# Weight loads of pieces two to four in the first stage: without a hold on the piece ahead, issued behind the first reciprocal roots in GpSimd's order

## The chip, the cores and the metric

The kernel runs on all 8 cores of one Trainium2 chip, each core on its own eighth of the batch (4096 tokens), with no exchange between cores. The metric is the device time in microseconds of the slowest core. Before the change it is 2673.89 us, the median of the runs shown.

## The reference

A trunk of two layers over x of 16 x 2048 x 1024, in float32:

```python
def reference(x, ...):
    h = x
    for i in range(2):
        if i == 0:
            h = h + conv_mixers(rms_norm(h, ev_norm_g), ev_w_in, ..., ev_w_out)
        else:
            h = h + chunked_spatial_gating(rms_norm(h, od_norm_g), od_w_in, ..., od_w_out)
        h = h + squared_relu_mlp(rms_norm(h, mlp_norm_g[i]), mlp_w1[i], mlp_w2[i])
    return rms_norm(h, final_norm_g)

def rms_norm(x, g):
    return x * lax.rsqrt(jnp.mean(x * x, axis=-1, keepdims=True) + 1e-6) * g

def conv_mixers(h, w_in, ...):           # the first stage of the kernel
    a_val, a_gate, b_gate, c_gate, b_val = split(h @ w_in)      # 5 x 512 columns
    a = silu(layer_norm(causal_depthwise_conv(a_val * sigmoid(a_gate), conv_a_w) + conv_a_b))
    b = b_gate * causal_depthwise_conv(c_gate * b_val, conv_b_w)
    return concatenate([a, b]) @ w_out
```

## The kernel before

**Tiling.** A core takes its 4096 tokens in four macro-tiles of 1024, and each macro-tile in eight tiles of 128 tokens. Per macro-tile four stages follow one another: `mixer0` (the convolution layer), an MLP, `mixer1` (the spatial gating), an MLP. The running sum `h` of a macro-tile stays in SBUF.

**The weight ring.** The weights pass through SBUF as 61 pieces per macro-tile, in the order in which they are used. Up to four slots of 8 KB per partition (seven in some stages) hold them. `issue_one` (line 385) issues the load of the next piece if a slot is free; `release` gives a slot back and issues what then fits. In the first pass a piece comes from the float32 weights and is cast on the way, by a DMA that GpSimd issues (line 409); used pieces are written back to a cache in DRAM by ACT's queue (line 426), and later passes load from there. The first five pieces are the five 512-column parts of `ev_w_in`. "Piece one" below is index 0 in the code, "pieces two to four" are the indices 1 to 3. Piece one is issued near the start of the program (line 475). Parts (m, s) of the gated conv input use piece one for m = 0, 1 and piece two for m = 2, 3; pieces three and four serve the second half of the stage.

**Order.** Each engine executes its instructions in the order in which the program text emits them, and a wait stops everything behind it on that engine. Waits are derived from the tiles that an operation reads and writes: what is listed in `reads` of an operation is waited for, whether or not the operation uses it. `issue_one` has a parameter `gate`, a list of such keys, which becomes the `reads` of the DMA.

**The first stage's start.** SP issues eight loads of x (line 469, one for each tile of 128 tokens, 512 KB each). Before `mixer0` of the first macro-tile, lines 1334 and 1335 issue pieces two to four: piece two with the keys of x's tile 6 as its gate, piece three with those of piece two, piece four with those of piece three. Then `mixer0` calls `norm_to_xnT`, which for tiles 0 to 3 emits, and for tiles 4 to 7 puts on a list that is worked off between the first matmul groups:

- the sum of squares (`stat_tb`, line 558, on ACT),
- the reciprocal root (`rstd`, lines 625 and 438, two instructions on GpSimd),
- the scaling of the tile (`xn_op`, on ACT at line 573 for even tiles, on DVE at line 579 for odd ones),
- the transposes (line 605, PE) and the copy to `xnT` with the gain (line 617, DVE).

The sum and root of tile t + 1 are emitted ahead of the scaling of tile t, so the first four tiles emit five roots. Behind them come the groups of eight matmuls (`fm_group`, line 765) with a sigmoid (line 1022) and a product (line 1023), the turn of the product through DRAM (`a_send`, lines 1031 and 1034, on SP: a send to `scr_a`, then a read into `A4`), the building of the conv's weights on DVE (`gen_cw`, line 499) and the convolution as matmuls (line 1045).

Of the kernel before, what the change touches and what calls it, by code (L numbers as in the profile page):

```python
# [20 lines left out]
LOW = 4  # L21
# [197 lines left out]
def build_program(n_mt=4):  # L219
# [22 lines left out]
    with contextlib.ExitStack() as es:  # L242
# [100 lines left out]
        where = {}  # L343
# [6 lines left out]
        def blocks(i):  # L350
            return pieces[i][0][:2] == "w1"

        def plain(i):
            return blocks(i) and pieces[i][1] == 0 and pieces[i][2] < PLAIN
# [4 lines left out]
        def fresh(i):  # L359
            return i // NPIECE <= first_mt(i)  # L360

        def store_back(i):
            return i // NPIECE == first_mt(i) and i + NPIECE < len(pieces)

        def size(i):
            return 2048 if plain(i) else 3584 if blocks(i) else 4096

        def place(i):
            wn, r0, _ = pieces[i]
            last = wn == "w2_1" and r0 == 3072  # L370
            top = LOW if low_only[0] or wn.startswith("ev") or last else NSLOT
            order = list(range(LOW, top)) + list(range(LOW)) if blocks(i) else list(range(top))
            order = [q for q in order if q not in live.values()]
            if not order:
                return None
            if not blocks(i):
                order = [q for q in order if q < LOW] or order
            q = min(order, key=lambda q: freed[q])
            live[i] = q
            return q  # L380

        def cached(i):
            return Tile(Z, where[i].off, (4096,), H16).v[:, 0:size(i)], where[i].k(0, size(i))

        def issue_one(gate=()):
            i = issued[0]
            if i >= len(pieces):
                return False
            wn, r0, c0 = pieces[i]
            q = place(i)  # L390
            if q is None:
                return False
            dt = H16 if wn in ("ev_w_in", "od_w_in", "w1_0", "w1_1") else B16
            t_ = where[i] = Tile(Z, q * 8 * KB, (8, 512), dt)
            issued[0] += 1
            if not fresh(i):
                dst, keys = cached(i)
                P.op("act" if in_mixer[0] else "sp", lambda e: e.dma_start(out=dst, in_=wcache[i % NPIECE][:, 0:size(i)]),
                     reads=[("wc", i % NPIECE)], writes=keys, dma=f"v{q}")
                return True  # L400
            if blocks(i):
                n = 2048
                src = W[wn][r0 * 4 + c0]
                dst = t_.v.rearrange("p a b -> p (a b)")[:, 0:n]
            else:
                n = 4096
                src = W[wn][r0:r0 + 1024, c0:c0 + 512].rearrange("(kc p) n -> p kc n", p=128)
                dst = t_.v
            P.op("pool", lambda e: e.dma_start(out=dst, in_=src),
                 reads=list(gate), writes=t_.k(0, n), dma=f"w{q}")  # L410
            return True

        def take(expect):
            i = cur[0]
            assert pieces[i] == expect, (pieces[i], expect)
            assert i < issued[0], (i, issued[0])
            cur[0] += 1
            if store_back(i) and (plain(i) or not blocks(i)):
                wb_left[i] = 2
            return i, i  # L420
# [31 lines left out]
        def release(i):  # L452
            q = live.pop(i)
            clock[0] += 1
            freed[q] = clock[0]
            while issue_one():
                pass
# [13 lines left out]
        def h_keys(tb):  # L471
            return [("h", tb, 0), ("h", tb, 1)]
# [9 lines left out]
        for tb in range(NTB):  # L482
            load_x(0, tb)
            if tb == 0:
                P.op("sp", lambda e: e.dma_start(out=wexp.v, in_=wexp_d.rearrange("p (g u) -> p g u", g=NG)),
                     writes=wexp.k(), dma="c1")
# [53 lines left out]
        def stcol(n=1):  # L540
            c = stc[0]
            if c + n > 64:
                c = 0
            stc[0] = (c + n) % 64
            return c
# [10 lines left out]
        def stat_tb(c0, tb, src=h_tile):  # L556
            ap, keys = src(tb)
            small("act", lambda e: e.activation(out=junk[:], in_=ap, func=AF.Square, scale=1.0 / 32,  # L558
                                                accum_out=st[:, c0 + tb:c0 + tb + 1]),
                  keys, [("st", c0 + tb), ("junk",)])  # L560
# [8 lines left out]
        def xn_op(c0, tb, eng="act", src=h_tile, dst=xn_tile):  # L569
            (ap, keys), (out, okeys) = src(tb), dst(tb)  # L570
            col = st[:, c0 + 8 + tb:c0 + 9 + tb]
            if eng == "act":
                small("act", lambda e: e.activation(out=out, in_=ap, func=AF.Copy, scale=col),  # L573
                      keys + [("st", c0 + 8 + tb)], okeys)
            elif eng == "pool":
                small("pool", lambda e: e.tensor_scalar(out=out, in0=ap, scalar1=col, scalar2=None, op0=ALU.mult),
                      keys + [("st", c0 + 8 + tb)], okeys)
            else:
                small("dve", lambda e: e.tensor_tensor(out=out, in0=ap, in1=col.to_broadcast([128, 1024]), op=ALU.mult),
                      keys + [("st", c0 + 8 + tb)], okeys)  # L580
# [17 lines left out]
        def tr_op(nidx, tb, src=xn_tile):  # L598
            xt, xkeys = src(tb)
            b = next_bank()  # L600
            tbk = banks[b][:].bitcast(H16)

            def tr(e):
                for kc in range(8):
                    r = e.transpose(tbk[:, kc * 128:(kc + 1) * 128], xt[:, kc * 128:(kc + 1) * 128], ident[:])  # L605
                return r
            P.op("pe", tr, reads=xkeys + [("ident",)], writes=[("ps", b)])
            gcol = sm[:, SM_G + nidx * 8:SM_G + nidx * 8 + 8]
            if nidx == 2:
                q, j = tb // NPH, tb % NPH  # L610
                small("dve", lambda e: e.tensor_tensor(
                    out=xnT[:, :, q * 512:(q + 1) * 512].rearrange("p k (n j r) -> p k n j r", n=4, j=NPH)[:, :, :, j, :],
                    in0=tbk.rearrange("p (k n r) -> p k n r", k=8, n=4),
                    in1=gcol.unsqueeze(2).unsqueeze(3).to_broadcast([128, 8, 4, 32]),
                    op=ALU.mult), [("ps", b), ("sm",)], xk(tb))
                return
            small("dve", lambda e: e.tensor_tensor(  # L617
                out=xnT[:, :, tb * 128:(tb + 1) * 128], in0=tbk.rearrange("p (k n) -> p k n", k=8),
                in1=gcol.unsqueeze(2).to_broadcast([128, 8, 128]),
                op=ALU.mult), [("ps", b), ("sm",)], xk(tb))  # L620

        def rstd(c0, tb, n=1):
            ks, kd = ([("st", c0 + b_ + tb + j) for j in range(n)] for b_ in (0, 8))
            out = st[:, c0 + 8 + tb:c0 + 8 + tb + n]
            small("pool", lambda e: e.tensor_scalar(out=out, in0=st[:, c0 + tb:c0 + tb + n], scalar1=RMS_EPS, scalar2=None,  # L625
                                                    op0=ALU.add), ks, kd)
            tt("pool", out, out, mhalf[:, 0:n], ALU.pow, kd + [("mhalf",)], kd)

        def norm_to_xnT(nidx):
            if xn_done[0]:  # L630
                xn_done[0] = False
                return
            c0 = stcol(16)

            def tile(tb):
                if tb + 1 < NTB:
                    stat_tb(c0, tb + 1)
                    rstd(c0, tb + 1)
                xn_op(c0, tb, "act" if tb % 2 == 0 else "dve")
                tr_op(nidx, tb)  # L640
            stat_tb(c0, 0)
            rstd(c0, 0)
            for tb in range(4):
                tile(tb)
            for tb in range(4, NTB):
                pend.append(lambda tb=tb: tile(tb))
# [358 lines left out]
        def mixer0(mt):  # L1005
            half = mt % 2
            norm_to_xnT(0)
            a_pc = [take(("ev_w_in", 0, c * 512)) for c in range(2)]
            a4k = [("A4", g) for g in range(NG)]
            if half == 0:  # L1010
# [181 lines left out]
            for gp in range(NG // 2):  # L1192
                conv_pair(gp)
                if mt == 0 and n_mt > 1 and gp % 2 == 1:
# [3 lines left out]
                        reads=cw.ki(g, g + 4), writes=[("cwd", g)], dma=f"kb{g}")  # L1198
# [132 lines left out]
            out_proj("od_w_out", yT, make_tail("norm", 3), lambda tb: sp_stage(5 + tb) if tb < 3 else None)  # L1331

        build_masks()
        for k in range(1, 4):
            issue_one(h_keys(6) if k == 1 else where[k - 1].k())
        for mt in range(n_mt):
            in_mixer[0] = True
            mixer0(mt)
# [74 lines left out]
```

How the kernel before makes its waits and increments, by code:

```python
            def dma_wait(engine, s, p, prev):  # L144
                for ep in range(prev // DLIM, (p - 1) // DLIM + 1):
                    hi = min(p, (ep + 1) * DLIM) - ep * DLIM
                    engine.wait_ge(sems[(s, ep)], 16 * hi)
# [6 lines left out]
                def body(engine, my=my, e=e):  # L154
                    for o in my:
                        for s, p, prev in o.waits:
                            if isinstance(s, tuple):
                                dma_wait(engine, s, p, prev)
                            else:
                                c = self.by_src[(s, p)].sigval
                                engine.wait_ge(sems[(s, (c - 1) // LIM)], (c - 1) % LIM + 1)
                        ins = o.fn(engine)
                        if o.dma is not None:
                            ins.then_inc(sems[(o.src, (o.pos - 1) // DLIM)], 16)
                        elif o.signal:
                            ins.then_inc(sems[(e, (o.sigval - 1) // LIM)], 1)
                    if e == "sp":
                        for d in final_waits:
                            dma_wait(engine, ("dma", d), self.dma_count[d], 0)
```

## Time and profile before

| | us |
|---|---|
| median of the runs shown | 2673.89 |
| lowest and highest of them | 2669.17, 3092.27 |
| the profiled execution, whole | 2671.95 |
| its span, slowest core (first to last instruction) | 2670.1 |
| spans of the 8 cores | 2655.8 to 2670.1 |
| PE busy in that span | 2544.1 (95%) |
| DVE, ACT, GpSimd busy | 1397.7, 1052.6, 832.9 |

The highest of the runs shown is a disturbed one, with one die at a lower clock, and is not compared with. The profile is of one execution, on its slowest core (core 4). Times in its rows are microseconds from the start of that core's span unless they are marked ns. PE is the matmul engine, PEld its weight loads, POOL is GpSimd; an engine's name with a q (SPq, POOLq, ACTq) is its instruction queue issuing a DMA. A line number such as L409 is a line of the kernel; a number such as x8 counts merged instructions. Tiles in the large SBUF region are all called Z.

### The profile page before, as it was taken

The numbers are of one execution on the slowest core, as the hardware profiler recorded it, in microseconds if no ns is written. First come the engines' busy times: TensorE is split into PE (matmuls) and PEld (weight loads), VectorE is DVE, ScalarE is ACT, GpSimd is POOL, SyncE is SP. The second block draws the span as 40 slices with busy tenths as digits, with TensorE's granted clock in tenths as the row PEclk, the third lists the DMA queues.
The fourth block names the chain that finished last, engine by engine and source line by source line (L and its number), as shares of the span: only waits on it lengthen the run. The fifth ranks groups of instructions, "written<-read, shape, count | busy, mean of one in ns | idle before, by whom it ended". The sixth has DMA issues, their size and how long they took to land.

```text
span 2670.1 us, 40519 instructions; the slowest of 8 cores (2655.8 to 2670.1 us)
## 1 busy us (share of the span) xinstructions
PE 2544.1 (95%) x12817; PEld 1216.9 (46%) x12952; DVE 1397.7 (52%) x2269; ACT 1052.6 (39%) x1792; POOL 832.9 (31%) x1028
## 2 busy tenths in 40 slices
PE   1879999999999999999999999999999999999998
PEld 0534444544454444444445444444445444445443
DVE  1666545754557434674456633565335753367334
ACT  1233236434434333543434422653543333364323
POOL 1023442445311333143331232322441133314323
PEclk9999999999999999999999999999999999999999
DMA  7677987557653332147655232313445423312321
GB/s 147 161 163 181 204 180 157 131 115 165 198 198 107 131 116 110 41 108 199 209 190 191 95 115 92 114 52 130 151 137 203 151 88 130 123 40 108 107 99 79
DMA packets 121904, 361.33 MB, mean 135 GB/s; under 512 B 24416, under 2 KB 70496, under 8 KB 104672
## 3 DMA queue, kind: packets, MB, share of 16 engines
q1 hardware_dynamic: 73536, 230.67, 25.0%
q0 software_dynamic: 37072, 55.58, 13.8%
q10 hardware_dynamic: 11088, 72.49, 7.4%
q8 instruction: 108, 1.77, 0.3%
q14 instruction: 100, 0.82, 0.1%
HBM read 326.20 MB, written 88.08 MB: 155 GB/s over the span
## 4 chain that ended last, share of the span: by engine, by line
PE 86%; DMA 5%; DVE 5%; issue 3%; ACT 1%; SPq 0%; DVEq 0%; POOL 0%; ACTq 0%; POOLq 0%
PE bank L925 33%; PE bank L837 25%; PE bank L778 11%; PE bank L765 9%; PE bank L908 3%; PE bank L605 2%; DVE Z L438 2%; PE bank L715 2%; DMA scr_a<-Z 2%; DMA scr_s<-Z 1%; PE bank L1045 1%; DMA Z<-ev_w_in 1%; DMA h<-x 1%; DVE Z L1165 1%; PE bank L1281 1%
## 5 line engine op out<-in xcount | busy, mean ns | idle before, releaser
L925 PE MATMUL bank<-Z 128*128 128x512 bf16 x3993 | 898.0, 379 | 5.4
L438 POOL TENSOR_TENSOR Z<-Z 128x512 bf16<-128x512 f32 x512 | 529.9, 1048 | 742.5 <-ACT Z L822 416.6
L786 DVE TENSOR_TENSOR h<-bank,h 128x512 f32<-128x512 f32 x640 | 432.1, 689 | 488.5 <-PE bank L925 385.1
L925 PEld LDWEIGHTS bank<-Z 128*128 128x128 bf16 x4096 | 398.8, 98 | 476.0 <-issue 0.2
L438 DVE TENSOR_TENSOR Z<-bank,Z 128x512 f32<-128x512 f32 x336 | 232.2, 691 | 483.2 <-PE bank L837 468.5
L837 PE MATMUL bank<-Z 128*128 128x512 f16 x1792 | 431.6, 381 | 9.7 <-DVE Z L438 9.5
L765 PE MATMUL bank<-xnT,Z 128*128 128x512 f16 x1792 | 400.1, 382 | 13.3 <-DVE Z L1174 8.1
L844 ACT ACTIVATE Z<-bank 128x512 f32<-128x512 f32 x336 | 189.7, 589 | 529.5 <-PE bank L837 528.3
L822 ACT ACTIVATE Z<-Z 128x512 f32<-128x512 f32 x336 | 211.4, 629 | 332.7 <-DVE Z L438 332.6
L837 PE MATMUL bank<-xnT,Z 128*128 128x512 f16 x1344 | 327.4, 380 | 0.0
L837 PEld LDWEIGHTS bank<-Z 128*128 128x128 f16 x1792 | 174.8, 98 | 225.3 <-issue 17.2
L765 PEld LDWEIGHTS bank<-xnT,Z 128*128 128x128 f16 x1792 | 174.7, 98 | 224.6 <-issue 23.9
L558 ACT ACTIVATE junk<-h 128x1024 bf16<-128x1024 f32 x136 | 143.6, 1056 | 309.4 <-DVE h L786 242.5
L837 PEld LDWEIGHTS bank<-xnT,Z 128*128 128x128 f16 x1344 | 131.6, 98 | 159.5 <-issue 1.7
L778 PE MATMUL bank<-Z 128*128 128x512 bf16 x804 | 182.7, 379 | 1.5
L625 POOL TENSOR_SCALAR st<-st 128x1 f32<-128x1 f32 x160 | 37.1, 232 | 449.9 <-ACT junk L558 448.6
L617 DVE TENSOR_TENSOR xnT<-bank,sm 128x1024 f16<-128x1024 f16 x96 | 116.2, 1219 | 82.4 <-PE bank L605 82.3
L822 ACT ACTIVATE Z<-bank 128x512 f32<-128x512 f32 x176 | 102.6, 588 | 84.9 <-PE bank L908 57.9
L573 ACT ACTIVATE xn_tm<-h,st 128x1024 f16<-128x1024 f32 x100 | 113.7, 1137 | 40.4 <-POOL st L438 39.8
L605 PE MATMUL bank<-ident,xn_tm 128*128 128x128 f16 x928 | 70.7, 223 | 61.0 <-ACT xn_tm L573 52.8
L778 PEld LDWEIGHTS bank<-Z 128*128 128x128 bf16 x832 | 79.8, 98 | 89.8
L908 PE MATMUL bank<-xnT,Z 128*128 128x512 f16 x512 | 115.7, 379 | 0.0
(100 smaller groups left out, 1808.5 us busy)
## 6 DMA issues: line engine op xcount, KB each, us to landing
Z<-wcache SPq DMA_DIRECT2D x66, 1024.0 KB, 5.0
Z<-wcache SPq DMA_DIRECT2D x55, 896.0 KB, 5.2
wcache<-Z ACTq DMA_DIRECT2D x29, 1024.0 KB, 9.1
wcache<-Z SPq DMA_DIRECT2D x28, 896.0 KB, 7.8
Z<-w POOLq DMA_DIRECT2D x48, 512.0 KB, 6.6
Z<-wcache ACTq DMA_DIRECT2D x21, 1024.0 KB, 5.6
h<-x SPq DMA_DIRECT2D x32, 512.0 KB, 8.8
Z<-w POOLq DMA_DIRECT2D x16, 1024.0 KB, 11.2
```

The lines of the kernel that those rows point to most:

```text
L438: P.op(eng, lambda e: e.tensor_tensor(out=out, in0=in0, in1=in1, op=op), reads=reads, writes=writes)
L558: small("act", lambda e: e.activation(out=junk[:], in_=ap, func=AF.Square, scale=1.0 / 32, accum_out=st[:, c0 + tb:c0 + tb + 1]), keys, [( ...
L605: r = e.transpose(tbk[:, kc * 128:(kc + 1) * 128], xt[:, kc * 128:(kc + 1) * 128], ident[:])
L617: small("dve", lambda e: e.tensor_tensor(out=xnT[:, :, tb * 128:(tb + 1) * 128], in0=tbk.rearrange("p (k n) -> p k n", k=8), in1=gcol.unsq ...
L765: r = e.matmul(banks[b][:], lhsT=where[slot].v[:, kc, m * 128:(m + 1) * 128], rhs=xnT[:, kc, s * 512:(s + 1) * 512], start=(kc == 0), stop ...
L778: r = e.matmul(banks[b][:], lhsT=lhs(kc, tb), rhs=where[slot].v[:, kc, :], start=(kc == 0), stop=(kc == 7))
L786: small("dve", lambda e: e.tensor_tensor(out=h[:, tb, d * 512:(d + 1) * 512], in0=banks[b][:], in1=h[:, tb, d * 512:(d + 1) * 512], op=ALU ...
L822: small("act", lambda e: e.activation(out=t_.v, in_=src, func=AF.Relu), rkeys, t_.k())
L837: ins = e.matmul(banks[bank][:], lhsT=t_.v[:, wb, kc * 128:(kc + 1) * 128], rhs=xf(kc), start=start and kc == 0, stop=stop and kc == 3, sk ...
L844: small("act", lambda e: e.activation(out=t_.v, in_=banks[b][:], func=AF.Copy), [("ps", b)], t_.k())
L908: r = e.matmul(banks[b][:], lhsT=t_.v[:, kc // 4 * 2 + k, kc % 4 * 128:kc % 4 * 128 + 128], rhs=xnT[:, kc, s_ * 512:(s_ + 1) * 512], start ...
L925: r = e.matmul(banks[b][:], lhsT=lhs(kc, tb), rhs=where[slot].v[:, kc, :], start=start and x_ == 0, stop=stop and x_ == len(ks) - 1)
```

## The change

The gates are gone, and the three issues stand in `mixer0` behind `norm_to_xnT`, thus in GpSimd's order behind the five roots that it emits for the first tiles, and ahead of the memset of `A4` (line 1011) and the roots of tiles 5 to 7. LOW is 4.

```diff
-        def issue_one(gate=()):
+        def issue_one():
@@
             P.op("pool", lambda e: e.dma_start(out=dst, in_=src),
-                 reads=list(gate), writes=t_.k(0, n), dma=f"w{q}")
+                 reads=[], writes=t_.k(0, n), dma=f"w{q}")
@@
         def mixer0(mt):
             half = mt % 2
             norm_to_xnT(0)
+            if mt == 0:
+                for _ in range(LOW - 1):
+                    issue_one()
             a_pc = [take(("ev_w_in", 0, c * 512)) for c in range(2)]
@@
         build_masks()
-        for k in range(1, 4):
-            issue_one(h_keys(6) if k == 1 else where[k - 1].k())
         for mt in range(n_mt):
```

## Rows read from the trace of the kernel before

**Rows 1.** Page: head; the chain that ended last, by engine.
```profile
span 2670.1 us, 40519 instructions; the slowest of 8 cores (2655.8 to 2670.1 us)
...
PE 86%; DMA 5%; DVE 5%; issue 3%; ACT 1%; SPq 0%; DVEq 0%; POOL 0%; ACTq 0%; POOLq 0%
```

**Rows 2.** Waits, 0 to 140: engine, line <- awaited: total, times, longest.
```profile
ACT xn_tm L573 <- POOL st L438: 37.4, 1, 37.4
...
POOL Z L409 <- DMA Z<-ev_w_in: 21.6, 2, 10.9
POOL Z L409 <- DMA h<-x: 20.5, 1, 20.5
```

**Rows 3.** Timeline, 0 to 75: start, duration, engine, line, operation [idle before].
```profile
1.56 1.15 POOL L409 DMA_DIRECT2D Z<-ev_w_in  x1 [0.88 <-POOLq L220]
...
9.80 1.06 ACT L558 ACTIVATE junk<-h 128x1024 bf16<-128x1024 f32 x1
...
49.46 0.87 POOL L409 DMA_DIRECT2D Z<-ev_w_in  x1 [10.68 <-DMA Z<-ev_w_in]
...
51.44 1.15 ACT L573 ACTIVATE xn_tm<-h,st 128x1024 f16<-128x1024 f32 x1 [37.35 <-POOL st L438]
...
54.03 1.23 DVE L617 TENSOR_TENSOR xnT<-bank,sm 128x1024 f16<-128x1024 f16 x1 [51.83 <-PE bank L605]
...
55.39 1.42 POOL L438 TENSOR_TENSOR st<-st,mhalf 128x1 f32<-128x1 f32 x1
...
59.93 1.21 DVE L579 TENSOR_TENSOR xn_tm<-h,st 128x1024 f16<-128x1024 f32 x1
...
63.78 3.57 PE L765 MATMUL bank<-xnT,Z 128*128 128x512 f16 x8 [1.48 <-DVE xnT L617]
...
68.98 1.14 ACT L573 ACTIVATE xn_tm<-h,st 128x1024 f16<-128x1024 f32 x1
```

**Rows 4.** Chain in order of time, 0 to 200: start, duration, what.
```profile
3.42 1.65 SPq L469
...
6.54 19.01 DMA h<-x
```

**Rows 5.** DMA issues: x tiles 3, 4, piece one; KB, us to landing.
```profile
h<-x SPq DMA_DIRECT2D x1, 512.0 KB, 14.6
...
h<-x SPq DMA_DIRECT2D x1, 512.0 KB, 15.7
...
Z<-ev_w_in POOLq DMA_DIRECT2D x1, 1024.0 KB, 24.7
```

**Rows 6.** DMA issues at 89.74, 140.23, 86.63, 90.49 and 105.52.
```profile
Z<-ev_w_in POOLq DMA_DIRECT2D x1, 1024.0 KB, 12.4
...
Z<-ev_w_out POOLq DMA_DIRECT2D x1, 1024.0 KB, 12.2
...
scr_a<-Z SPq DMA_DIRECT2D x1, 256.0 KB, 2.5
...
scr_a<-Z SPq DMA_DIRECT2D x1, 256.0 KB, 9.7
...
Z<-scr_a SPq DMA_DIRECT2D x1, 256.0 KB, 9.4
```

**Rows 7.** Timeline, 75 to 210: piece two's write-back; the conv's second half.
```profile
87.88 0.33 ACTq L426 DMA_DIRECT2D wcache<-Z  x1
...
115.24 9.71 PE L1045 MATMUL bank<-Z 128*128 128x256 bf16 x72 [4.41 <-ACT Z L1057]
```

**Rows 8.** Windows: span, busy of PE, PEld, DVE, ACT, POOL; clock, DMA share, GB/s.
```profile
79.10:89.70 10.60, 10.59 (x36) 4.20 (x37) 3.68 (x4) 1.19 (x2) 0.00 (x0) 0.72 0.19 66
89.70:102.70 13.00, 13.00 (x62) 5.88 (x61) 11.76 (x12) 2.39 (x4) 0.97 (x1) 1.00 0.95 193
```

**Rows 9.** Spans and mean granted clock of the cores: core 3.
```profile
core 3: 2658.6 us, clock 0.993
```

**Rows 10.** Timeline of core 3, 40 to 130: its first matmul of line 765.
```profile
57.02 3.57 PE L765 MATMUL bank<-xnT,Z 128*128 128x512 f16 x8 [1.48 <-DVE xnT L617]
```

## The prediction

> **What bounds the kernel now.** I read the page's head and its chain first, then the waits of the first 140 us, then the timeline of that stretch in order, and the DMA issues one at a time for landing times. The chain is TensorE over most of the span: PE holds 86% of it [rows 1]. A change in one early stage can therefore give back only time in which PE has nothing to do, and there is one large piece of that: the start. In the waits, ACT's first normalisation stands 37.4 us for a result of GpSimd, while GpSimd in turn stands 20.5 us for a transfer of x and 21.6 us, in two waits, for weight transfers [rows 2]. The reader is to see one queue here. GpSimd executes in order, the three held weight loads stand in its queue ahead of the first reciprocal root, and so the root of a tile that has been in SBUF for forty microseconds waits for three megabytes of weights that nobody needs yet. In the timeline the first sum of squares runs at 9.80, the last held load is issued at 49.46 and takes 0.87 us, and the first scaled tile starts at 51.44, right after the first root [rows 3]. The first real matmul (8 of 128x512, line 765) starts at 63.78 [rows 3]. Call this t0: everything behind it in the stage hangs on it by waits between engines, with no wait for a fixed time.
>
> That lateness of t0 reaches the end can be seen without any change: in the same execution core 3 starts that matmul at 57.02 [rows 10] and its span is 2658.6 us [rows 9] against 2670.1 for the slowest core [rows 1]. It is 6.8 us earlier at t0 and 11.5 us shorter. One pair proves no slope, but it speaks against an early gain vanishing.
>
> **What the edit removes and where t0 goes.** The three waits leave GpSimd's queue, and the first five roots move ahead of the three issues. Now x decides, then the chain of the first four tiles. x's tile 3 is issued at 3.42 [rows 4] and takes 14.6 us to land [rows 5]: 18.0. Its sum of squares takes 1.06 us [rows 3], estimated at 1.2 with the read of the accumulator that follows it: 19.2. ACT then scales tile 2: start 19.2. From a scaled tile's start to the DVE copy that puts it into xnT is 54.03 - 51.44 = 2.59 us [rows 3]: 21.8. That copy takes 1.23 us, and DVE scales tile 3 behind it: 23.0. From that point before, 59.93, to t0, 63.78, were 3.85 us [rows 3]: t0 = 26.8. The other condition is piece one, issued at 1.56 [rows 3] and landing after 24.7 us [rows 5]: 26.3. The two meet almost; the later is 26.8. Shift of t0: 63.78 - 26.8 = **37.0 us**. Its lower bound is a t0 at 28.5, where x and piece one run 2 us late (35 us), its upper bound 26.3 (37.5 us).
>
> **What the moved issues cost GpSimd.** Tile 4 of x lands about 20.8 (issued at about 5.1, when the 1.65 us of the row before it end [rows 4], plus 15.7 [rows 5]); its sum of squares ends at 22.0, its root at about 23.0, and then come three issues of 0.87 us [rows 3]: they stand at 23.1, 24.0 and 24.9 and are over at 25.7. Behind them queue a short memset and the roots of tiles 5 to 7. The first of these that someone waits for is tile 6's: its scaling on ACT stood at 68.98 [rows 3], so t0 + 5.2 = 32.0. x's tile 6 lands at 25.6 (6.54 + 19.01 [rows 4]), its root could be done at 27.7. That leaves 4.3 us of cover, so I put the issues at nothing; without that cover they cost their 2.6 us. A nearby row warns a little: the power instruction of the root at 55.39 took 1.42 us [rows 3], so this queue can be slowed from outside for a microsecond or so. An issue delayed like that stays inside the cover.
>
> The Trainium skill has a rule that speaks against this place: "SBUF — State Buffer", section "SBUF: two separate sides", says GpSimd cannot write DMA descriptors while DVE holds the port pair they share, and the page gives 3.1 us instead of 0.62 for a load beside such a copy. By that figure three issues would be over at an estimated 32.4 instead of 25.7 and the sum would be worse by about 1 us, since only tile 5's root would pass its need. The page also says that tensor_tensor has no mode that takes the lock so, and tensor_tensor is what DVE runs there; no row here shows a stretched issue.
>
> **What the three loads cost as transfers.** Pieces two to four used to follow one another with nothing of their kind beside them. Now they are in GpSimd's ring together, behind the end of piece one. A load of this size took 12.4 us beside the write-back and the shuffle, and 12.2 with three half-size loads issued right behind it [rows 6]: loads behind it barely slow the first. The worst load of the trace is piece one beside all of x, 24.7 us [rows 5]. So piece two lands between 23.1 + 12.2 = 35.3 and 23.1 + 24.7 = 47.8. It is first wanted by its own write-back on ACT's queue, at 87.88 before [rows 7], that is t0 + 24.1 = 50.9. Covered at both ends. Pieces three and four follow at up to 12.4 us each, by 60 to 73; they are not wanted before the conv matmuls whose second half began at 115.24 [rows 7], t0 + 51.5 = 78.3. Covered. If the cover on piece two were gone, ACT would stand ahead of its sigmoids and PE would run out of banks, microsecond for microsecond.
>
> **Where a cost is left.** Between t0 + 23 and t0 + 30 the ring was empty; now it holds pieces three and four. In this stretch the gated conv input is turned through DRAM (scr_a out, A4 in), by SP, each step waiting for the one before. The first send took 2.5 us on empty engines, the second 9.7 beside a load, a read back up to 9.4 [rows 6]. The conv's second half starts at 115.24, after the read of 9.4 us, so this chain does set PE's time there. If the first send goes from 2.5 to 4.6 (halfway in kind: beside a load's tail), SP issues the second about 1.5 us later and the chain moves by as much. At the other end all sends and reads take 9.7 and 9.4: the first read then lands some 11 us later, the chain's slack before the conv takes some of it, and by stepping through SP's order the conv's second half is about 9 us late. Below, nothing is lost, as loads were in flight from t0 + 26 anyway. I take **1.5 us**, near the lower end, because the later transfers already met a load before.
>
> **Sum.** The profiled execution takes 2671.95 us outside and 2670.1 in span. 2671.95 - 37.0 + 1.5 = 2636.45, so 2636.5 us, 1.3% under. The median shown, 2673.89, is 1.9 above the profiled time and the lowest run 2.8 below it; I keep the profiled base and put that spread into the range.
>
> **Rivals.**
> - *The shuffle becomes late.* The loads in the ring hold sends and reads at their worst rows: loss 5 to 12 us, time at its bound of 9: 2671.95 - 37.0 + 9 = 2644. For it: the 2.5 against 9.7 [rows 6]. Against: the late part of the chain had loads beside it already. The Trainium skill, "DMA: Bandwidth & Descriptors", section "Queues, rings and completion order", says each DMA engine takes turns between the queues it has work for, packet by packet. By it the ring's length wouldn't matter, only that it isn't empty, which points to the small end of this loss; the rows agree as far as 9.7 and 9.4 appear beside a single load.
> - *GpSimd is held in its issues.* The trace never shows three loads of a megabyte issued back to back. If the third must wait until the first has landed (35.3), the root of tile 6 is about 37 instead of 27.7, 5 us past its need: 2641. If it must wait for two (47.8): 18 us late, 2654. Every issue of the row's kind takes 0.9, with two in flight too, which speaks against it.
> - *The gain is given back later.* The stretch in which the first pass streams its weights may run at the transfers' pace and not PE's. If half of 37 goes, the time is 2655. Against it: core 3's earlier start stayed [rows 9, 10].
> - *Slower than before: the granted clock.* Place: t0 to the end of the conv. A 128x512 matmul takes 13.00/62 = 0.210 us at clock 1.00 [rows 8] and 3.57/8 = 0.446 in the first, cold group [rows 3]; a stretch at 0.72 was paid there already [rows 8]. With 128 such matmuls and 144 of half the width, half clock (1.2 GHz) throughout costs 128 x 0.236 + 144 x 0.118 = 47 us, less about 5 that is paid now: 42, more than the 35.5 gained: 2678. It decides only if five sixths of the stage are cold. The sole way there is a new gap ahead of each group; the waits above don't make one.
>
> **How the numbers follow.** Forecast (loss of at most 5 us): 0.74, its own range 2630 to 2641. Late shuffle: 0.11. Held issues: 0.05. Given back: 0.04. Slower by the clock: 0.02. More gain than the sum, from cores whose start was late for the same reason and whose loads now also end earlier: 0.04. The range 2627 to 2650 takes in the forecast with the runs' spread, the late shuffle and the smaller form of the held issues. About 2%, some 53 us, is what a measurement can tell from no change here. No case but unforeseen extra gain reaches it on the fast side, since t0 itself was only 63.78: faster 0.03; slower 0.01; within 2%: 0.96.
>
> **What would show it right or wrong.** Right: in the timeline the first root at about 11 to 12, the three issues together at about 23 to 26, the first line-765 matmul between 26 and 29, and GpSimd's waits for x and ev_w_in gone from the list. Shuffle: the lengths of the scr_a sends and the start of the conv's second half against t0 (51.5 us before). Held issues: an issue much over 1 us, or PE's transposes of tiles 5 to 7 waiting. Given back: t0 early, yet the span shorter by much less. Wrong altogether: t0 above 35, or piece two landing after t0 + 24.

## The result and the profile after

The changed kernel takes 2639.48 us (median of the runs shown), and its ratio to the kernel before is 0.9878 with a 95% interval of 0.9849 to 0.9907. The forecast was 2636.5 us. The profiled execution takes 2639.52 us, its slowest core has a span of 2637.8 us and is core 2, where it had been core 4.

In many runs of the experiments two cores had a mean granted clock of about 0.98, which adds some 20 us to the slowest core, so beside the ratios the table of the experiments gives the median of the runs in which every core had 0.986 or more, called undisturbed.

The head of the page after and its chain by engine, to be read beside [rows 1]:

```profile
span 2637.8 us, 40652 instructions; the slowest of 8 cores (2627.9 to 2637.8 us)
...
PE 89%; DVE 5%; DMA 3%; issue 2%; ACT 0%; SPq 0%; DVEq 0%; POOL 0%; POOLq 0%; ACTq 0%
```

PE's share of the chain rises from 86 to 89% and the transfers' falls from 5 to 3%: what left is waiting time.

The waits of the first 105 us on core 2, to be read beside [rows 2] (engine and line, what was waited for: total, times, longest):

```profile
POOL Z L409 <- PE bank L765: 32.7, 3, 18.7
...
POOL st L625 <- ACT junk L558: 16.7, 7, 6.3
PE bank L605 <- POOL st L438: 15.4, 1, 15.4
```

GpSimd's waits for x and for ev_w_in are gone from its loads. The one left there is for a free slot after the first matmuls. What GpSimd now waits for in the first 30 us is ACT's sums of squares, and they follow x.

The timeline of core 2, to be read beside [rows 3] (line 1025 is the former 1022):

```profile
11.89 0.23 POOL L625 TENSOR_SCALAR st<-st 128x1 f32<-128x1 f32 x1 [6.29 <-ACT junk L558]
...
23.03 2.74 POOL L409 DMA_DIRECT2D Z<-ev_w_in  x3
...
27.68 3.57 PE L765 MATMUL bank<-xnT,Z 128*128 128x512 f16 x8 [1.96 <-DMA Z<-ev_w_in]
...
32.88 1.14 ACT L573 ACTIVATE xn_tm<-h,st 128x1024 f16<-128x1024 f32 x1
```

The first root runs at 11.89, the three loads are issued in one row at 23.03 and take 2.74 us together, and the first matmul of line 765 (t0) stands at 27.68, released by piece one. Tile 6 is scaled at 32.88, 5.2 us behind t0 as before: the issues delayed nobody.

The landing times of pieces two and four on the same core (KB, us from issue to landing):

```profile
Z<-ev_w_in POOLq DMA_DIRECT2D x1, 1024.0 KB, 17.4
...
Z<-ev_w_in POOLq DMA_DIRECT2D x1, 1024.0 KB, 27.1
```

Piece two landed at 23.0 + 17.4 = 40.4, well before it was wanted (its write-back stands at 51.77); piece four, issued at about 24.9, at 52.0, which is t0 + 24.

Since the slowest core changed from one kernel to the other, I read the same marks from the timelines of all eight cores and give their means:

| mean of 8 cores, us | before | after | difference |
|---|---|---|---|
| t0 (first matmul of line 765) | 60.4 | 27.0 | -33.3 |
| end of the conv matmuls, from t0 | 58.7 | 62.8 | +4.1 |
| end of the out projection's first three tiles (line 715), from t0 | 129.5 | 133.8 | +4.3 |
| span | 2662.8 | 2632.2 | -30.6 |

So 33.3 us come off the start, some 4 are lost by the end of the convolution, and from there on nothing more is lost. On core 4, for which the prediction was worked out, t0 went from 63.78 to 26.64 and the conv's end, from t0, from 61.2 to 63.2.

The loss is in the turn of the conv input through DRAM. Core 4 after, first read and second send (compare [rows 6]):

```profile
Z<-scr_a SPq DMA_DIRECT2D x1, 256.0 KB, 12.3
...
scr_a<-Z SPq DMA_DIRECT2D x1, 256.0 KB, 12.9
```

On this core the same first read took 5.6 us before:

```profile
Z<-scr_a SPq DMA_DIRECT2D x1, 256.0 KB, 5.6
```

Of the eight cores seven have a first send or a first read of over 10 us after the change; before, none was over 6. In the mean the first send went from 2.4 to 6.4 us and the first read from 5.3 to 8.8, while the second send stayed at about 10. The weight loads themselves hardly moved: piece four lands at 53.3 in the mean, where it had landed at 54.9. It is the stage that came forward by 33 us, so that the turn now begins while piece four is still landing. In the waits of core 4 between 26 and 200 us PE stands for the turn (the second line is for a later turn through DRAM, scr_s to mixT, ahead of the out projection):

```profile
PE bank L1048 <- DMA Z<-scr_a: 7.1, 2, 6.7
PE bank L715 <- DMA Z<-scr_s: 4.4, 1, 4.4
```

### The profile page after: what moved, and what is told of

Same layout as the page of the kernel before. It is cut to its first block, busy times and chain, and to the rows that moved or that the text cites. A ratio compares the mean times of both kernels' runs of the same rounds, so it can differ in the third digit from the quotient of the medians.

```text
span 2637.8 us, 40652 instructions; the slowest of 8 cores (2627.9 to 2637.8 us)
## 1 busy us (share of the span) xinstructions
PE 2550.2 (97%) x12952; PEld 1218.2 (46%) x12952; DVE 1396.7 (53%) x2269; ACT 1052.8 (40%) x1792; POOL 833.6 (32%) x1028
## 4 chain that ended last, share of the span: by engine, by line
PE 89%; DVE 5%; DMA 3%; issue 2%; ACT 0%; SPq 0%; DVEq 0%; POOL 0%; POOLq 0%; ACTq 0%
PE bank L925 34%; PE bank L837 26%; PE bank L778 11%; PE bank L765 10%; PE bank L908 3%; PE bank L605 2%; PE bank L1048 2%; DVE Z L438 2%; DMA scr_s<-Z 2%; PE bank L715 2%; DMA Z<-ev_w_in 1%; DVE Z L1168 1%; PE bank L1284 1%; DVE Z L499 0%; DVE Z L1096 0%
## 5 line engine op out<-in xcount | busy, mean ns | idle before, releaser
L925 PE MATMUL bank<-Z 128*128 128x512 bf16 x4096 | 910.3, 379 | 0.0
L778 PE MATMUL bank<-Z 128*128 128x512 bf16 x832 | 186.1, 379 | 0.0
L625 POOL TENSOR_SCALAR st<-st 128x1 f32<-128x1 f32 x160 | 37.8, 236 | 459.7 <-ACT junk L558 458.4
L778 PE MATMUL bank<-Z,xnT 128*128 128x512 f16 x512 | 115.1, 379 | 0.0
```

The lines of the kernel that those rows point to most:

```text
L778: r = e.matmul(banks[b][:], lhsT=lhs(kc, tb), rhs=where[slot].v[:, kc, :], start=(kc == 0), stop=(kc == 7))
L925: r = e.matmul(banks[b][:], lhsT=lhs(kc, tb), rhs=where[slot].v[:, kc, :], start=start and x_ == 0, stop=stop and x_ == len(ks) - 1)
```

## The experiments

Theory A: GpSimd's queue was the whole cost of the start, and where it is free x and piece one decide. Its rivals: the place behind the roots matters by itself, or the transfers one after another do. Theory S, formed on the trace after: the 4 us that are lost belong to weight loads beside the turn. Its rivals are P, added after the long hold below (the loads have to pass before the second turn anyway, so what the first turn gains the second loses), and M: the cores now start together and meet in memory.

| kernel (series) | ratio to before, 95% interval | median of undisturbed runs (number) | t0 | conv's end from t0 |
|---|---|---|---|---|
| before, series 1, 2, 3 | 1 | 2671.9 (17), 2670.9 (8), 2673.3 (9) | 60.4 | 58.7 |
| changed, repeated (1) | 0.9926 (0.9883 to 0.9969) | 2639.9 (2) | 27.2 | 62.7 |
| changed, again (3) | 0.9921 (0.9883 to 0.9958) | 2641.2 (2) | 27.0 | 63.5 |
| gates off, old place (1) | 0.9907 (0.9859 to 0.9955) | 2638.6 (3) | 27.3 | 61.3 |
| gates kept, new place (1) | 0.9964 (0.9921 to 1.0008) | 2658.5 (5) | 27.2 | 81.1 |
| one gate, old place (3) | 0.9956 (0.9916 to 0.9997) | 2654.2 (3) | 42.2 | 59.3 |
| long hold from piece four (1) | 0.9977 (0.9927 to 1.0028) | 2653.0 (2) | 27.3 | 54.2 |
| hold of loads five and six (2) | 0.9915 (0.9868 to 0.9963) | 2643.7 (5) | 27.0 | 54.3 |
| hold at both turns (2) | 0.9868 (0.9772 to 0.9963) | 2625.5 (2) | 27.2 | 54.4 |
| hold at the second turn (2) | 0.9898 (0.9782 to 1.0014) | 2629.9 (1) | 27.4 | 62.2 |
| hold at both turns, again (3) | 0.9890 (0.9842 to 0.9937) | none | 27.3 | 54.0 |

Line numbers in the rows below differ by a few from kernel to kernel, as lines were added. t0 and the conv's end are means over the eight cores of the profiled execution; the row of before has them from its first profile. The rows come from three series of runs on three chips; the changed kernel ran in the first and the third. The diffs of the two gate experiments in the old place are against the kernel before, the others against the changed kernel.

**The changed kernel as a base.** No edit; run twice, in the first and in the third series.

> The changed kernel unaltered, as the base for the others on the same chip. Both theories: ratio to the kernel before 0.985 to 0.990, first line-765 matmul at 26 to 29 us on every core, conv matmuls over some 62 to 64 us after it.

> The changed kernel unaltered, on the same chip as the next run. Ratio to the kernel before about 0.988, 2637 to 2642 us.

t0 is where it was on the first chip, 26.4 to 28.1 in both, and so is the loss. Both ratios came out higher than expected, 0.9926 and 0.9921; the undisturbed runs, at 2638.6 to 2641.3, did not.

**Gates off, old place.** Half of the change: no waits, but the loads are issued ahead of all roots.

```diff
         for k in range(1, 4):
-            issue_one(h_keys(6) if k == 1 else where[k - 1].k())
+            issue_one()
```

> Undoes the move alone: the three loads have no gate but stand ahead of the first root in GpSimd's order, as before the change. Theory A (the gain is GpSimd's queue set free; x and the ring decide the rest): the loads go out by about 8 us, the roots start at 11 to 12 all the same, piece one still lands first at 26 or so, t0 27 to 29, ratio within 0.002 of the changed kernel's (2637 to 2643 us). Theory B (the place behind the roots matters, because the loads take engine time from x): x's tiles 3 to 7 land 5 us or more later, t0 at 32 or later, 2645 us or more.

Its timeline on core 4:

```profile
5.84 2.67 POOL L409 DMA_DIRECT2D Z<-ev_w_in  x3 [0.25 <-issue]
...
11.60 0.23 POOL L625 TENSOR_SCALAR st<-st 128x1 f32<-128x1 f32 x1 [3.09 <-ACT junk L558]
...
28.21 2.29 PE L765 MATMUL bank<-xnT,Z 128*128 128x512 f16 x5 [2.58 <-DMA Z<-ev_w_in]
```

The loads are out by 8.5, the first root waits for ACT alone, and the mean t0 is 27.3 against 27.0 and 27.2. x's first seven tiles land as in the changed kernel, the last one 1.4 to 1.7 us later (28.9 in the mean). The place behind the roots buys nothing once the gates are gone, and theory A holds. Issued 17 us earlier, pieces two to four land only 1 to 2 us earlier (37.8 instead of 39.2 for piece two, some 11 us behind piece one), so they took next to none of x's time.

**Gates kept, new place.** The other half.

```diff
             if mt == 0:
-                for _ in range(LOW - 1):
-                    issue_one()
+                for k in range(1, LOW):
+                    issue_one(h_keys(6) if k == 1 else where[k - 1].k())
```

> The move alone: the loads stand behind the first five roots, but piece two still waits for x's tile 6, piece three for piece two, piece four for piece three. Theory A (a wait in GpSimd's queue holds what stands behind it): t0 at 26 to 28 as in the changed kernel, but the roots of tiles 5 to 7 stand behind the last gate, at about 45 to 50, so the second half of the tiles is some 15 to 18 us late: 2653 to 2658 us. Theory B (one load after another is what costs, wherever it stands): no better than before, about 2670. Theory C (the gates cost nothing once the first roots are ahead): as the changed kernel, 2639.

Core 4's timeline:

```profile
26.45 3.57 PE L765 MATMUL bank<-xnT,Z 128*128 128x512 f16 x8 [1.77 <-DMA Z<-ev_w_in]
26.58 0.98 POOL L409 DMA_DIRECT2D Z<-ev_w_in  x1 [3.81 <-DMA h<-x]
...
40.34 0.88 POOL L409 DMA_DIRECT2D Z<-ev_w_in  x1 [12.79 <-DMA Z<-ev_w_in]
...
50.23 0.88 POOL L409 DMA_DIRECT2D Z<-ev_w_in  x1 [9.02 <-DMA Z<-ev_w_in]
...
52.52 1.23 DVE L579 TENSOR_TENSOR xn_tm<-h,st 128x1024 f16<-128x1024 f32 x1 [20.73 <-POOL st L438]
...
53.90 1.01 PE L605 MATMUL bank<-ident,xn_tm 128*128 128x128 f16 x8 [21.71 <-DVE xn_tm L579]
```

PE starts at 26.45 and then stands 21.7 us for tile 5, whose root is queued behind the last gate at 50.23. More than half of the gain is lost: 2658.5 instead of 2639.9, 18.6 us, a little more than theory A had (15 to 18). The wait is the cost, and it falls on whatever stands behind it.

**One gate, old place.** A dose between none and all: the gate on x's tile 6 stays, the two on weights go.

```diff
-            issue_one(h_keys(6) if k == 1 else where[k - 1].k())
+            issue_one(h_keys(6) if k == 1 else ())
```

> The order of before with one gate left: piece two waits for x's tile 6, pieces three and four go out behind it with no gate, and the roots stand behind them. A dose between before (about 48 us of hold) and the changed kernel (none). Theory A (t0 and the end follow the hold of GpSimd's queue one for one): GpSimd is free at about 26 + 2.7 = 29, t0 follows 13 us later at 42 instead of 27, and the time is 15 us above the changed kernel's, 2652 to 2656. Theory B (the early stage is bound by the weights' landing or by memory anyway): t0 moves, but the end stays within 5 us of the changed kernel's, 2638 to 2644.

```profile
26.79 2.68 POOL L409 DMA_DIRECT2D Z<-ev_w_in  x3 [21.18 <-DMA h<-x]
29.54 0.23 POOL L625 TENSOR_SCALAR st<-st 128x1 f32<-128x1 f32 x1
...
42.91 2.72 PE L765 MATMUL bank<-xnT,Z 128*128 128x512 f16 x6 [1.48 <-DVE xnT L617]
```

The timeline of core 4 shows GpSimd free at 29.5 and t0 at 42.9, 13.4 us later, as before: 49.46 + 0.87 = 50.3 to 63.78 is 13.5 [rows 3]. The mean t0 is 15.0 to 15.2 us above the changed kernel's two, the undisturbed time 13.0 to 14.3 above. One for one, less a little: the conv's end is at t0 + 59.3, so this kernel does not pay the 4 us. Its loads start nearly as early as in the changed kernel, but have 15 us more before the turn begins.

**Long hold from piece four.** Only pieces two and three go out behind the roots; everything later waits for the halo copy on GpSimd (it saves the end of A4 for the next macro-tile), whose own wait is for the turned conv input.

```diff
+                hold[0] = True
-                for _ in range(LOW - 1):
+                for _ in range(LOW - 2):
                     issue_one()
@@
-            while issue_one():
+            while not hold[0] and issue_one():
@@ behind the halo copy
+            if mt == 0:
+                hold[0] = False
+                while issue_one():
+                    pass
```

> The changed kernel, but only pieces two and three go out behind the roots; piece four and all later loads wait until the halo copy on GpSimd, that is until the turned input of the convolution has landed, so no weight load is in the ring while it is turned through DRAM. Theory S (the turn is slowed by weight loads beside it): sends and reads take 2 to 6 us instead of up to 12, the last read lands by t0 + 50 instead of t0 + 57, the conv ends by t0 + 56 instead of t0 + 63, and the time is 4 to 7 us under the changed kernel's, 2632 to 2636. Theory M (the cores now start together and meet in memory, whatever this core's ring holds): sends and reads stay at 9 to 12 us and the conv ends at t0 + 61 or later, 2638 or more. If the late loads are missed by the second half of the stage, PE waits there for weights and the time is above the changed kernel's.

Core 4's first read and second send are now

```profile
Z<-scr_a SPq DMA_DIRECT2D x1, 256.0 KB, 4.2
...
scr_a<-Z SPq DMA_DIRECT2D x1, 256.0 KB, 4.2
```

and the conv ends at t0 + 54.2, 8.5 us earlier than in the changed kernel on the same chip. On the stage theory S is right and M falls: the eight cores start together here as well (t0 26.2 to 28.2) and no send or read of this turn exceeds 5.8 us. On the time only the expectation's last sentence came true: 2653.0, 13 us worse. The PE waits of core 4 between 26 and 180 us say where it went:

```profile
PE bank L716 <- DMA Z<-scr_s: 19.6, 1, 19.6
PE bank L766 <- DMA Z<-ev_w_in: 12.7, 2, 10.6
```

Piece four came too late, and the loads that had been held now lay beside the second turn (scr_s to mixT), which feeds the out projection.

**Hold of loads five and six.** Piece four early again; only the next two loads wait for the halo copy (below, `stop_at` bounds the index that `issue_one` may issue).

```diff
+                stop_at[0] = LOW
@@ behind the halo copy
+                stop_at[0] = 1 << 30
+                while issue_one():
+                    pass
```

> The changed kernel with its three loads as they are, but the fifth and sixth load (the last piece of ev_w_in, the first of ev_w_out) wait for the halo copy instead of going out as soon as a slot is free. Theory S (loads in the ring slow the turn of the conv input): the first send and read still meet the tail of piece four, the later ones take 2 to 6 us, the conv ends at t0 + 56 to 59 instead of t0 + 62.7, and since only two loads move and are landed before the second turn begins, the gain stays: 4 to 6 us under the changed kernel, 2633 to 2637. Theory P (total load work must pass before the second turn whatever the order, so what the first turn gains the second loses, as with the longer hold): the out projection's second half starts no earlier than t0 + 126 and the time is 2640 or more.

The conv ends at t0 + 54.3, but the time is 2643.7, so theory P was right of this kernel: what the first turn gains the second loses. The first turn also shows which load slows it. Piece four lands at t0 + 24.6 in the mean, still beside the turn's start, and yet the first send and the first read take 3.3 and 4.3 us; so it is not the tail of piece four alone, but the fifth load on top of it. In the second turn PE waits 19.9 us on core 4, and one send of 256 KB, issued at 111.1, took 31.9. It landed 1.6 us behind the read that SP had issued 0.9 us ahead of it, which took 31.3:

```profile
PE bank L717 <- DMA Z<-scr_s: 19.9, 1, 19.9
```

```profile
scr_s<-Z SPq DMA_DIRECT2D x1, 256.0 KB, 31.9
Z<-scr_s SPq DMA_DIRECT2D x1, 128.0 KB, 31.3
```

**Hold at the second turn, and at both.** The loads of the first MLP's weights (index 7 and up) wait until the last part of mixT, the out projection's input, has landed; in the second kernel together with the hold of loads five and six. The diff shows where they are let go; until then `stop_at` is 7.

```diff
+            if mt == 0:
+                stop_at[0] = 1 << 30
+                gate.extend(mixT.ki(3))
+                while issue_one():
+                    pass
+                gate.clear()
             out_proj_split("ev_w_out", mixT, make_tail("norm", 1))
```

> The changed kernel with the hold of the second turn alone: only the loads of the first MLP's weights wait until mixT has landed. Theory S: the conv ends at t0 + 62 to 63 as in the changed kernel, the second turn is faster by 5 to 8 us, and the time is 2631 to 2635. Theory P: the same, but the MLP starts late and the time is 2638 or more.

> As the run before, and the loads of the first MLP's weights wait until the second turn (scr_s to mixT) has landed. Theory S: sends and reads of the second turn no longer meet loads, the out projection's second half starts at t0 + 112 to 118 instead of t0 + 126 and the time is 10 to 14 us under the changed kernel's, 2625 to 2630. Theory P: the MLP's first weights are then late, PE waits for them at the start of the MLP (t0 + 147 or so in the kernel before), and the gain is given back: 2636 or more.

> The kernel with both turns clear of weight loads, again, beside the changed one on the same chip. Theory S: 12 to 16 us under it, 2622 to 2628, ratio to the kernel before about 0.982. If the earlier difference came from the chip, the two lie within 5 us.

With the second hold alone the out projection's first tiles end at t0 + 122.2 (mean), against 133.8 in the changed kernel, and the one undisturbed run is at 2629.9, both better than theory S had expected. With both holds they end at t0 + 118.6 and 119.2, and the two undisturbed runs are at 2624.4 and 2626.7, some 14 us under the changed kernel's 2639.9, which is from another chip (there the kernel before took 2671.9, here 2670.9). On the chip where both ran, no run of this kernel had all cores at 0.986. The six cores of its profiled execution that had were at 2611.1 to 2624.4 us, the eight of the changed kernel at 2627.2 to 2639.5; their ratios, 0.9890 and 0.9921, have intervals that overlap, and the expected 0.982 was missed. In the kernel with both holds the loads go out at 134.28 on core 4, in one row:

```profile
134.28 3.15 POOL L411 DMA_DIRECT2D Z<-w  x5 [34.77 <-DMA Z<-scr_s]
```

and PE's largest waits of that core between 26 and 200 us are

```profile
PE bank L767 <- DVE xnT L619: 3.0, 2, 1.5
PE bank L839 <- DVE Z L440: 2.7, 1, 2.7
...
PE bank L717 <- DMA Z<-scr_s: 1.6, 1, 1.6
```

with none for the MLP's weights, on this core or any other up to 400 us: the hold cost nothing there, and theory P falls for it. By its undisturbed runs and cores this version beats both kernels; by the ratios alone it could not be told from the changed one.

## Why the prediction was right or wrong

**The mechanism held at each step.** GpSimd's queue was the hold: taking the waits away brings t0 to 27, leaving one brings it to 42, and moving the issues with their waits moves the stall to tile 5. The steps of the working came out as follows; a step that is read on one core names it.

- *t0 = 26.8, from x's tile 3 and the chain behind it, piece one at 26.3.* Core 4 has 26.64; the eight cores lie between 26.2 and 28.4. On three of them piece one is the last to come, on five the DVE chain: the near tie was real.
- *Shift of 37.0 us.* Right for core 4 (37.1), but core 4 was the one with the latest t0 before. The mean over the cores is 33.3, and the time is that of the slowest core, which was another one after the change. The term was sized on the one core that had the most to gain.
- *The three issues at nothing.* 2.74 us on core 2 against 2.6 forecast, and tile 6 still scaled at t0 + 5.2. The Trainium skill's warning ("SBUF — State Buffer", section "SBUF: two separate sides") about DVE keeping GpSimd from writing descriptors did not show: the three issues stand beside DVE multiplies and are as short as the single ones before. Those are tensor_tensor, which the Trainium skill excepts there, so the trace agrees with it. (The prediction's estimate by the Trainium skill's figure has a slip: with the issues over at 32.4 tile 6's root, needed at 32.0, would have been late too, not tile 5's alone.)
- *Piece two between 35.3 and 47.8.* 40.4 on core 2. Inside, though the 12.2 us for a load with others behind it was too low, and with it the reading that loads behind barely slow the first; it took 17.4.
- *A loss of 1.5 us in the turn.* It is 2.0 on core 4 and 4.1 in the mean of the cores, from nothing to 8.4 on single ones; this is the term that was mis-sized. The reason given for the low end, that the later transfers already met a load before, was right of the second send (10.1 and 9.9 us). It left out the first read, and put the first send at 4.6: in the mean they took 8.8 and 6.4, so that the first read landed 7.9 us later from t0, and all that follows in SP's order came behind it. Before, the ring had been empty from t0 - 4.8 to t0 + 26 on core 4, and not from t0 + 23 to t0 + 30 as the prediction has it, and the first send had met no load at all; now it and the read found piece four still landing, until t0 + 24 and later, and the fifth load issued at about t0 + 25 on top of it. That the loads beside the turn are the cause is shown by the two holds of them, which end the conv at t0 + 54. The rival of the late shuffle was thus partly true beside the forecast and not instead of it.
- *Sum.* -33.3 + 4.3 gives -29.0 at the out projection against a mean span shorter by 30.6. The time of 2639.5 is 3.0 us above the forecast and inside its range. The two errors, 3.7 in the shift and 2.8 in the loss (4.3 at the out projection for 1.5), have the same sign and make some 6.4; about 1.5 of it came back behind the out projection, and 1.7 because the slowest core was 7.3 us above the mean span before and is 5.6 above it now. The prediction has neither of these two, so that it came within 3 us is in part luck.

**The step that failed is the last one**, that about 2% is what a measurement can tell from no change here, and with it the 0.96 put on "within 2%". The interval of the ratio, 0.9849 to 0.9907, tells 1.2% apart from 1, and the forecast itself had 1.3%. The undisturbed runs of the kernel before lie within 2664.9 to 2678.3 in every series, the changed kernel's within 2637.9 to 2641.3. They don't overlap. A sum that says 35 us for a mechanism seen on every core was a forecast of faster, and the text should have said so.

**Of the other rivals** the held issues did not occur (2.74 us for three), and the granted clock is the same, 0.992 to 0.996 over the cores of the profiled execution before and 0.992 to 0.995 after. That the gain would be given back later was wrong as stated: what is lost is lost by the end of the conv, at t0 + 63.

**Open.** The Trainium skill ("DMA: Bandwidth & Descriptors", section "Queues, rings and completion order") has each DMA engine take turns between the queues that it has work for; by that only an occupied queue would matter and not its length. The runs here do not settle it. In the first turn the first read took 4.3 us beside the tail of piece four and 8.8 where the fifth load joined it, but these differ in how long a load was beside it too. The send of 31.9 us ended right behind the read of 31.3 ahead of it, and the DMA engines of that core were busy throughout from 75 to 135 us (a share of 1.02 to 1.11); whether the loads' number, the write-backs beside them or memory shared with other cores made the pair so long stays open.

## What to carry to other kernels

A wait in the order of an engine that both issues loads and computes is paid by everything behind it, so take the wait off or put the issue where nothing is queued; where it is issued then hardly matters. When an early stall goes, ask what the loads now lie beside, for the stage comes forward and the loads may not: here it was a small chain of dependent 256 KB transfers, and keeping weight loads away from both such chains was worth another 14 us or so (two undisturbed runs), though keeping them away from the first alone was worth nothing. Size a shift on all cores and not on the slowest one, since the slowest may be so because of the very stall that goes.

## What the runs showed of the hardware

- The first send of the conv's turn, 256 KB, took 2.3 to 3.2 us where no weight load was in flight (all cores before, and with the long hold) and up to 13.3 beside 1 MB loads (core 2 with the hold at the second turn). A later send took 31.9 once, behind a read of 31.3.
- Three 1 MB loads issued within 2.74 us were together as long as one at a time, but each was longer: on core 2 the first took 17.4 us and the third 27.1 from its own issue, where one at a time they had taken 10.3, 9.5 and 8.7. From the first issue to the last landing it was 28.9 us, and 29.6 before.
- Loads issued 17 us earlier, at 5.8 instead of 23, while most of x was still in flight, left t0 and x's first seven tiles as they were (t0 27.3 against 27.2) and landed only 1 to 2 us earlier.
